# Sub-norm of one branch: each head's square root signalled by itself, its scaling done one group of products earlier

## The edit

The root of the prompt's columns (all heads at once) moves from the end of the four roots to their front; each of the other roots gives a signal of its own, and the four scalings sit at other places: before, after the merges of groups 2, 3, 4 and 5; now, after the first addition of group 2 and after the merges of groups 2, 3 and 4. Each scaling waits for its own root. Nothing is computed differently.

```diff
-SUB_AT = [(0, 1, 0), (0, 1, 1), (1, 0, 0), (1, 0, 1)]
+SUB_AT = [(0, 1, 0, 1), (0, 1, 0, 6), (0, 1, 1, 6), (1, 0, 0, 6)]
...
-                                if g == 1 and q == 0 and r in (0, 1, 3, 5):
-                                    h = (0, 1, 3, 5).index(r)
+                                if g == 1 and q == 0 and r in (0, 1, 3, 5, 6):
                                     act.wait_ge(sig["sub_summed"], l + 1)
-                                    a_(rt1[:, h, 0:TS], W[h][:, :], ACT.Sqrt, bias=eps, scale=1.0 / P)
-                                    if h == H - 1:
-                                        a_(rt1[:, :, TS:T], h4(W[4]), ACT.Sqrt, bias=eps, scale=1.0 / P)\
+                                    if r == 0:
+                                        a_(rt1[:, :, TS:T], h4(W[4]), ACT.Sqrt, bias=eps, scale=1.0 / P)
+                                    else:
+                                        h = (1, 3, 5, 6).index(r)
+                                        a_(rt1[:, h, 0:TS], W[h][:, :], ACT.Sqrt, bias=eps, scale=1.0 / P)\
                                             .then_inc(sig["layer_rooted"], 1)
...
                 def scale_sub(h):
 
+                    dve.wait_ge(sig["layer_rooted"], 6 * l + 3 + h)
                     if h == 0:
-                        dve.wait_ge(sig["layer_rooted"], 3 * l + 3)
...
                                 TT(x, x, y, ALU.add).then_inc(sig["parts_added"], 1)
+                                if (b, half, g, r) in SUB_AT:
+                                    scale_sub(SUB_AT.index((b, half, g, r)))
...
-                            if (b, half, g) in SUB_AT:
-                                scale_sub(SUB_AT.index((b, half, g)))
+                            if (b, half, g, 6) in SUB_AT:
+                                scale_sub(SUB_AT.index((b, half, g, 6)))
```

More of the change, by code:

```diff
@@ L2606, in _ @@
                 STT(orms, orms, 1.0 / P, ssq, ALU.mult, ALU.add).then_inc(sig["token_sums"], 1)
-                dve.wait_ge(sig["layer_rooted"], 3 * l + 1)
+                dve.wait_ge(sig["layer_rooted"], 6 * l + 1)
                 ch.link(v_.reciprocal(orms, orms))
@@ L2634, in _ @@
                     if br == 0:
-                        dve.wait_ge(sig["layer_rooted"], 3 * l + 2)
+                        dve.wait_ge(sig["layer_rooted"], 6 * l + 2)
                         ch.link(TT(lamc, lam4[:, 3:4], lam4[:, 2:3], ALU.subtract))
```

## What the kernel has to compute

```python
oa = diff_attention(qa, ka, va, lam, lw['g_subln'], lam_init)
# inside it, per head: rmsnorm over the 128 columns of the head, times g_subln, times (1 - lam_init)
merged = (sigmoid(ga) * (oa @ lw['w_br_a'])
        + sigmoid(gb) * (ob @ lw['w_br_b'])
        + sigmoid(gc) * (oc @ lw['w_br_c']))
x = x + gt1 * (merged @ lw['w_out'])
```

## Where the time went without the edit

| what | value |
|---|---|
| median of 3 runs | 3044.75 us (3043.58 to 3046.3) |
| the profiled execution: its own time, its span | 3043.78 us, 3041.9 us |
| mean granted TensorE clock | 0.991 of full speed |
| PE, PEld busy | 2952.3 us (97%), 1629.4 us (54%) |
| DVE busy | 1321.9 us (43%) |
| ACT, POOL busy | 656.2 us (22%), 552.1 us (18%) |
| chain of work that ended last | PE 91%, DVE 4%, ACT 3%, DMA 1%, issue 1% |
| the stage's products, line 1613 | 672 records, median 432 ns, in two stretches: from 775.5 and up to 2396 us |

### One profiled run, no edit

One profiled execution on the slowest core, in us unless ns is written; L12 is line 12 of the kernel. 1 busy time (PEld: TensorE's weight loads), 2 busy tenths in 40 slices (PEclk: granted clock), 3 DMA queues, 4 the chain that ended last, 5 costly groups with the idle time before them and its releaser, 6 DMA issues.

```text
span 3041.9 us, 49828 instructions
## 1 busy us (share of the span) xinstructions
PE 2952.3 (97%) x21610; PEld 1629.4 (54%) x21610; DVE 1321.9 (43%) x2416; ACT 656.2 (22%) x1549; POOL 552.1 (18%) x630
## 2 busy tenths in 40 slices
PE   7999999999999999999999999999999999999998
PEld 3554667766655444444455546677566554444443
DVE  4459743365564121221254696443646532122123
ACT  3141002244533000000032410122535230000001
POOL 0011007622411000000100100275224110000000
PEclk9999999999999999999999999999999999999999
DMA  6245422432344999999941553324324359999996
GB/s 267 112 155 194 156 104 99 152 141 75 126 168 146 410 397 399 403 399 396 372 196 58 185 184 140 132 88 166 110 75 145 145 206 406 400 402 397 398 402 274
DMA packets 100217, 698.18 MB, mean 230 GB/s; under 512 B 11498, under 2 KB 22806, under 8 KB 64416
## 3 DMA queue, kind: packets, MB, share of 16 engines
q1 hardware_dynamic: 73216, 616.59, 51.5%
q0 software_dynamic: 20736, 62.80, 7.0%
q10 hardware_dynamic: 6048, 15.62, 1.4%
HBM read 619.97 MB, written 74.99 MB: 228 GB/s over the span
## 4 chain that ended last, share of the span: by engine, by line
PE 91%; DVE 4%; ACT 3%; DMA 1%; issue 1%; ACTq 0%; DVEq 0%; POOLq 0%
PE unit L1798 15%; PE work L1801 11%; PE unit L1253 7%; PE unit L1219 7%; PE work L1798 7%; PE unit L1173 7%; PE unit L1231 5%; PE unit L1656 4%; PE unit L1272 3%; PE unit L1613 3%; PE unit L1163 2%; PE unit L1210 2%; PE work L1417 1%; PE work L1187 1%; PE work L1440 1%; PE unit L1269 1%
## 5 line engine op out<-in xcount | busy, mean ns | idle before, releaser
L2857 DVE SCALAR_TENSOR_TENSOR arena<-work,arena 32x256 f32<-32x256 f32 x128 | 61.7, 482 | 533.5 <-PE work L1801 532.1
L1798 PE MATMUL unit<-ring,arena 128*32 128x512 f32 x2112 | 242.6, 600 | 3.3 <-DVE arena L2845 3.3
L1219 PE MATMUL unit<-hT,ring 128*128 128x512 f32 x512 | 225.3, 594 | 0.0
L1173 PE MATMUL unit<-hT,ring 128*128 128x512 f32 x512 | 222.2, 593 | 0.0
L1126 POOL DMA_INDIRECT moe_sum<-arena,slotu x30 | 43.2, 1440 | 941.5 <-DVE arena L2862 941.5
L2322 ACT ACTIVATE arena<-work 128x512 f32<-128x512 f32 x32 | 19.1, 597 | 822.4 <-PE work L1816 822.4
L1801 PE MATMUL work<-ring,arena 128*32 128x256 f32 x3072 | 183.8, 380 | 2.4 <-DVE arena L2845 2.4
L1173 PEld LDWEIGHTS unit<-hT,ring 128*128 128x128 f32 x512 | 96.2, 190 | 115.7 <-issue 115.3
L1219 PEld LDWEIGHTS unit<-hT,ring 128*128 128x128 f32 x512 | 95.0, 190 | 109.3 <-issue 109.3
L1798 PEld LDWEIGHTS unit<-ring,arena 128*32 128x32 f32 x2112 | 69.7, 111 | 148.6 <-issue 142.8
L1801 PEld LDWEIGHTS work<-ring,arena 128*32 128x32 f32 x3072 | 97.3, 110 | 92.2 <-issue 39.6
(11 more groups left out here) (471 smaller groups left out, 4950.7 us busy)
## 6 DMA issues: line engine op xcount, KB each, us to landing
ring<-in_w_e_up SPq DMA_DIRECT2D x64, 2048.0 KB, 19.3
ring<-in_w_in SPq DMA_DIRECT2D x32, 2048.0 KB, 11.0
arena<-in_w_e_gate SPq DMA_DIRECT2D x32, 2048.0 KB, 17.8
arena<-in_w_e_down SPq DMA_DIRECT2D x32, 2048.0 KB, 20.2
xT<-in_w_e_gate SPq DMA_DIRECT2D x30, 2048.0 KB, 17.8
ring<-in_w_e_down SPq DMA_DIRECT2D x30, 2048.0 KB, 18.2
ring<-in_w_ada SPq DMA_DIRECT2D x24, 2048.0 KB, 9.7
arena<-spill SPq DMA_DIRECT2D x18, 1280.0 KB, 6.0
```

The lines of the kernel that those rows point to most:

```text
L1173: last = mm(bank[:, :], w[:, k, m * P:(m + 1) * P], src[:, k, 0:TS], start=k == 0, stop=k == kk - 1)
L1219: last = mm(bank[:, :], w[:, k, m * P:(m + 1) * P], hT[:, k, 0:TS], start=k == 0, stop=k == KD - 1)
L1798: last = mm(big[SLOTP * c:SLOTP * c + SLOTP, :], x[:, s0:s0 + SLOTP], w[:, kk, 512 * (c // 2):512 * (c // 2) + 512], start=k == 0, stop=k ...
L2857: STT(y[SLS:SLS + SLOTP, 256 * c:256 * c + 256], W[5][r, 0:256], gpro[r, e:e + 1], gatep[r, :], ALU.mult, ALU.mult)
```

## On the chip

New time over old: 1.0037, so close to no change.

The changed kernel takes 3057.8 us as the median of 5 runs (3054.11 to 3058.89), the kernel before 3044.75 us beside it (3043.58 to 3047.35): a ratio of 1.0037 with a 95% interval of 1.0026 to 1.0047. It is slower by about 0.4%, outside the range of 3040 to 3050.5 us.

A forecast was written before the change was run, and what follows sets the result against it. TensorE bounds the launch, VectorE this stage; per layer -1.9 us, +2 to 4 us of slower VectorE and perhaps -1 us for the clock sum to nearly zero: 3045.5 us, between 3040 and 3050.5.

The forecast's parts named there:

- The wait of TensorE: ScalarE and TensorE would wait about 2.6 us longer in group 4, then for group 5's merge at group 7's start.
- the slower VectorE: Additions and merges of groups 5 and 6 would run beside GpSimd's branch a sums, costing 2 to 4 us per layer.
- about when it came before: Group 8 would follow some 8 us behind group 7's wait, at about its time in the kernel before.
- group 3's additions 3 us later: Group 3's additions would come 3 us later, behind the second scaling.
- The gain of 1.9 us: First reciprocal fills VectorE's 1.90 us idle time in group 2; group 6's merge could come 1.9 us earlier per layer.
- The slower case that was named: Group 7 and group 8 both wait in full, some 4 us a layer, 3053 us; slower by over 0.2% had 0.13.
- a clock that stays up: Shorter waits keep the TensorE clock up, perhaps -1 us per layer.

## Afterwards

### Why the prediction was wrong

The prediction was no change, 3045.5 us, with 13% for slower; measured are 3057.8 us, 0.37% more.

**The main cause.** With the scalings one group earlier, GpSimd's four sums for branch a start while VectorE adds and merges group 5, and slow it: that work of VectorE took 9.45 us in the changed kernel. With GpSimd made to wait until group 5's merge was done, and nothing else undone, it took 4.35 us and the kernel 3045.42 us, the time of the kernel before (ratio 1.0001, interval 0.9991 to 1.001). The late merge of group 5 holds ScalarE's copies, and with them TensorE, at the start of group 7. Before the change the late merge was group 6's, and it held group 8, one group later in the stage.

**What was right.** VectorE, not TensorE, sets the pace in this stage: it was busy 20.84 of 21.21 us from group 3's additions through the last scaling. The wait of TensorE did move, as forecast, to group 4 (4.11 us, where it was 1.06) and to the start of group 7 (4.08 us). Additions beside GpSimd's sums did take 3.98 us, as in the kernel before.

**The step that failed: the slower VectorE, put at 2 to 4 us a layer.** The prediction let TensorE wait for group 5's merge at the start of group 7 and had group 8 follow some 8 us behind, "about when it came before". With its own terms that comes out. Before, group 5's merge ended (839.51 + 1.49) - 775.5 = 65.5 us after the stage's first product. The fourth scaling, which ran behind it from 841.0 to 845.9 us and now runs ahead of it, adds 4.9 us, the filled idle time takes 1.9 us off, and 2 to 4 us of slower VectorE make it 70.5 to 72.5 us. A group is seven products, and by the undisturbed run of 104 matmuls (26 products in 28.23 us) it takes 7.6 us, so group 8 would be due at 78.1 to 80.1 us; before, its copies restarted at 855.39 - 775.5 = 79.9 us. But VectorE lost 8.0 us, not 2 to 4: 65.5 + 4.9 - 1.9 + 8.0 = 76.5 us, and there the copies for group 7 did restart (851.16 - 774.7 = 76.5 us; smaller differences, up to 0.8 us each, cancel). That is 3.4 us earlier than group 8's restart before, but with one group more still to run: 7.6 - 3.4 gives 4.2 us lost in the layer, and the stage measured 114.3 against 110.1 us. In both layers this is 8.5 us of the profiled difference of 10.4 us.

**Where the 8.0 us lie.** Group 5 lost 9.29 - 4.27 = 5.0 us (additions and the two merge operations: 3.98, 2.61 and 2.70 us against 1.29, 1.49 and 1.49). The additions alone are 2.7 of this, and the trace before had the price of the merges too: there group 6's last merge operation took 2.70 us beside the same sums and group 5's 1.49 us without them. Group 3 lost another 3.0 us, which the prediction put at nothing without a reason: it put group 3's additions 3 us later, and did not ask what GpSimd does at that time. There lie the sums of branch a's first weights, and the additions took 4.50 us instead of 2.36, the merge 2.35 instead of 1.49. With those weight sums moved out of the way, the kernel took 3048.62 us instead of 3057.8. So the two losses add up ahead of one wait, and taking away either gives back most of the time.

**The gain of 1.9 us was hardly there either.** With only the first scaling moved into group 2 and the other three where they were, the kernel took 3044.25 us (ratio 0.9997, interval 0.9988 to 1.0007), and group 6's merge came 0.4 us earlier instead of 1.9. The idle time was filled, but the operations that were pushed back fell further beside GpSimd: two additions of group 2 took 3.03 us instead of 2.55, and group 3's three took 3.43 instead of 2.36.

**The slower case that was named.** The prediction gave 3053 us for the case that group 7 and group 8 both wait in full, some 4 us a layer. The size came near the measured 4.2 us a layer, by luck: TensorE waited 4.08 us at group 7 and not at all at group 8.

**The clock.** The prediction credited 1 us for a clock that stays up. Instead the granted clock fell to 0.50, TensorE's 1.2 GHz level, in the 4 us behind the new wait in group 4. But that was not what was lost: with GpSimd's sums made to wait for group 5's merge, a wait of 4.12 us in group 4 and a granted clock of 0.62 behind it were still there, and the kernel took 3045.42 us. And with the wait in group 4 cut from 4.11 to 0.90 us by moving one scaling behind group 3's additions, the kernel still took 3055.48 us, and the wait at group 7 ended at the same time, having grown from 4.08 to 6.58 us.

**What stays open.** About 2 us of the profiled difference lie outside the two stages. Most of that is one run of 32 matmuls in the second layer, some 60 us behind the stage, which took 5.45 us instead of 3.82, with the granted clock at 0.83 in that stretch. Before, then after, and the stretch after (start and end; length; busy us of PE, PEld, DVE, ACT and POOL; granted clock; DMA share; GB/s):

```profile
2458.33 3.82 PE L1668 MATMUL unit<-arena,ring 128*128 128x128 f32 x32
2466.51 5.45 PE L1668 MATMUL unit<-arena,ring 128*128 128x128 f32 x32
2468.00:2476.00 8.00, 8.00 (x61) 7.92 (x61) 4.05 (x10) 1.83 (x7) 1.24 (x2) 0.83 0.12 27
```

In the first layer the 128 matmuls of this line spread over 25.1 us in both kernels, in the second over 23.5 us before and 25.2 us after. Whether the change causes that, no run shows. The median of the runs is up by 13 us where the profiled execution is up by 10.4, and no run here tells where the rest comes from.

### What to carry to other kernels

When an operation is moved forward on one engine, look up what it releases on the others, and what those will then run beside: here it released GpSimd's sums one group early onto VectorE's additions. When a wait moves to an earlier point of a stage, compare the times at that point and add what is still to run behind it; coming 3.4 us earlier lost 4.2 us, since it was a group earlier. And a wait on TensorE that a later wait on the same busy engine absorbs is not worth removing: taking 3.2 us off the first of two left the end of the second where it was.

### What the runs showed of the hardware

Beside GpSimd, VectorE's additions of 128x320 float32 with both inputs in SBUF took 1.33 us instead of 0.43 (three in 3.98 against 1.29 us), the operations of 128x1280 2.61 to 2.70 us instead of 1.49. The reciprocal of 128x640, with one input, took 4.14 us whether GpSimd worked beside it for over half of its time (at 815.48 us) or not at all (at 836.69 us). So it matters which of VectorE's operations are put beside GpSimd's. The Trainium skill, "SBUF — State Buffer", section "Who interferes with whom", says that a VectorE instruction with two SBUF inputs contends with a GpSimd instruction that reads SBUF, and that one with at most one SBUF input, outside the modes that use both ports, does not. The trace agrees on both, with the numbers just given; which mode the reciprocal ran in, no run here shows.

The second surprise was the price of a wait of a few microseconds. After a wait of 4.08 us, 28 matmuls took 9.46 us; after one of 1.35 us, in the kernel with the first weight sums later, the same 28 took 7.78 us, with the granted clock at 1.00 in their stretch. The length of the wait alone does not settle it: with the second scaling behind group 3's additions, TensorE waited 0.90 us, did 20 matmuls, waited 1.97 us, and over the 4 us behind that the granted clock was 0.64; the 56 matmuls there took 17.11 us, where the undisturbed pace gives 15.2.

The rows, changed kernel first (behind the wait in group 4, then behind that at group 7). The columns are start and end, length, busy us and count of each engine, granted clock, DMA share and GB/s:

```profile
core 0: us, PE busy (x) PEld busy (x) DVE busy (x) ACT busy (x) POOL busy (x), PEclk, DMA share, GB/s
822.60:826.60 4.00, 3.98 (x7) 2.34 (x8) 3.87 (x3) 3.31 (x5) 3.48 (x3) 0.50 0.02 6
851.70:855.70 4.00, 3.96 (x10) 2.69 (x11) 3.87 (x4) 1.72 (x5) 3.92 (x4) 0.65 0.85 320
```

The kernel with the weight sums later, behind its wait at group 7:

```profile
849.60:857.40 7.80, 7.77 (x28) 5.23 (x28) 7.63 (x5) 3.64 (x8) 7.64 (x6) 1.00 0.57 185
```

And the kernel with the second scaling behind group 3's additions, behind its 1.97 us:

```profile
828.00:832.00 4.00, 3.81 (x9) 2.60 (x10) 3.96 (x2) 1.53 (x5) 0.00 (x0) 0.64 0.82 294
```

In the first row TensorE counts as busy for 3.98 of 4.00 us, and did 7 matmuls; the undisturbed run of 104 in 28.23 us gives 14.7 for 4 us.
